# First branch-weight tiles in buffers of their own, and gate tiles returned by another queue

## The chip, the cores and the metric

The kernel runs on one NeuronCore of a Trainium2 chip. The metric is the time of one execution on the device in microseconds (us). TensorE (PE in the profile) multiplies into PSUM, VectorE (DVE), ScalarE (ACT) and GpSimd (POOL) work on tiles, SyncE (SP) issues transfers. Every engine runs its own instruction list in order, and the engines meet in semaphores. Transfers are issued by SyncE and ScalarE from a queue each, and some by GpSimd.

## The reference, cut to what matters

One inference step of a two-layer decoder trunk for 544 token rows (512 of a prompt, 32 of samples), model width 1024, in float32. Each layer:

```
h = RMSNorm(x);  u = h @ W_in        # three branches and three gate logits of width 1024
o_a, o_b, o_c = rwkv7(u), retention(u), hgrn2(u)          # 512 wide each
p = einsum('btcw,cwd->btcd', [o_a, o_b, o_c], W_branch)   # to width 1024
m = sum over c of sigmoid(u_gate[c]) * p[c]
x = x + m @ W_out
x = x + (silu(h2 @ W_gate) * (h2 @ W_up)) @ W_ffn_out     # h2 = RMSNorm(x)
```

The change touches `m`: the projection of the three branches by `W_branch`, its gates, and the border to `m @ W_out`.

## The kernel before, in words

Tokens lie along the free dimension in two halves of 272, channels on the 128 partitions. Products are taken in three parts: each operand is split into a high and a low part (`HH` and `HL`, `OH` and `OL`, ...), and `three_products` issues high x high, high x low and low x high for both halves (line 638), so a weight tile of 128 x 128 costs six matmuls. GpSimd splits weights with two instructions, `tensor_scalar` for the high part (line 496) and `tensor_tensor` for the low part (line 498); ScalarE and VectorE split the rows (`high` at line 1153, `low` at line 1478).

Weights are loaded by SyncE into one of four slots of `W` (`RING_TURNS` says which). The split goes into a buffer ("place") that `SPLIT_TURNS` assigns. Semaphores count the uses of a place: GpSimd may split into it when TensorE has done all earlier uses (`split_used`), and SyncE may load a slot again when GpSimd has split it (`used`) or, in the stages, when TensorE has used it. In the four branch stages of a layer the places are the four rows of `WS`, 512 columns each, and a tile of 1024 columns takes two (halves "a" and "b"); the low part goes back into the slot. From the merge on a place is a pair of a high and a low buffer, in `SW`: place 0 is all of `WS` (1024 columns each), place 1 two buffers of 1024 columns and place 2 two of 512 columns in `BIGR`, which shares its memory with the work space `BIG` of the branches.

Each layer runs the stages (`stage` three times, then `last`), then merge, out, norm, ffn1 and ffn2. Gate logits are computed in the stages, tiles `G0` to `G8` in `last`; the tail of `last` is filled with C0 to C3 and G1 to G8, so G7 and G8 are its last two weight tiles. ScalarE stores each gate tile to DRAM (`GD`) and they come back in the merge as `SG`.

The merge has four turns `i` of six weight tiles, b00, b01, b02, b10, b11, b12 (`MERGE`), 24 matmuls each; b01 means output tile 0 of the turn, branch 1. The tiles go to the places 0, 1, 2, 0, 1, 2. VectorE multiplies each result with its gate (line 1817), adds the three (lines 1819, 1822) and makes the low part of M; ScalarE takes the sigmoid of the gates (line 1384) and the high part of M. Three PSUM tiles serve the six in turn.

SyncE's list in the merge: for each of the six tiles, a load of weights (line 400), then the gate of the same index (line 456). In the first turn the loads of b00, b01 and b02 wait until TensorE has used G6, G7 and G8. Every gate waits for `act_done` and `dve_done`, ScalarE's and VectorE's marks that the branch section has ended, and for its product of the turn before. GpSimd's list: it waits until TensorE has used all four rows of `WS`, splits b00, waits for the two marks, and splits b01 and the rest. ScalarE's list: high parts of the branch outputs, with G8's copy and store between them; then it issues the reload of `X` (2176 KB, line 1378), and goes on to the gates. In the out stage the tile t0 goes to place 0, t1 to place 1.

Of the kernel before, what the change touches and what calls it, by code (L numbers as in the profile page):

```python
# [33 lines left out]
KD = D // P  # L34
# [10 lines left out]
FF_T = 22  # L45
# [100 lines left out]
def in_halves(uses, before):  # L146
# [12 lines left out]
    ("out", KD // 2, [("t0", 0), ("t1", 1)]),  # L159
    ("ffn1", FF_T // 2, [("g0", 0), ("u0", 1), ("g1", 0), ("u1", 1)]),  # L160
    ("ffn2", FF_T, [("t0", 0), ("t1", 1)]),
# [13 lines left out]
def trunk(nc, A, OUT, XD):  # L175
    with ExitStack() as ctx:
# [7 lines left out]
        def blocks_of(v, q):  # L184

            return v[:, q:q + 2].rearrange("p a b -> p (a b)")
# [114 lines left out]
        def carve_split(n):  # L301
# [8 lines left out]
        SW = [tuple(blocks_of(WS, 2 * q) for q in range(2)), (carve_split(1024), carve_split(1024)),  # L310
              (carve_split(512), carve_split(512))]
# [69 lines left out]
        def _(sp):  # L381
# [21 lines left out]
            with sp.Fori(0, DEPTH) as l:  # L403
# [38 lines left out]
                with sp.Fori(0, KD // 2) as i:  # L442
                    for s, use in enumerate(MERGE):
                        if s < 3:
                            tile = tiles_of("last")[s - 3] + "b"
                            sp.wait_ge(split_used[SPLIT_TURNS.place("last", tile)], SPLIT_TURNS.earlier(l, "last", 0, tile) + 2)
                            sp.sem_inc(sp_go, 1)
                        load(l, "merge", i, use, A["w_br"][bass.ds(l * N_GATES + i * 6 + s, 1)], 512)
                        waiting = GD[bass.ds(i * 6 + s, 1)].rearrange("a p n -> p (a n)")

                        sp.wait_ge(act_done, l * 8 + 9)
                        sp.wait_ge(dve_done, l * 8 + 9)
                        sp.sem_inc(sp_go, 1)
                        wait_emptied(sp, l, "merge", i - 1, use)
                        sp.wait_ge(gate_stored, (l * N_GATES + i * 6 + s) * 16 + 32)
                        sp.dma_start(SG[:, s], waiting).then_inc(gate_in[s], 16)
# [23 lines left out]
        def _(pool):  # L480
# [31 lines left out]
            with pool.Fori(0, DEPTH) as l:  # L512
# [82 lines left out]
                pool.wait_ge(split_used[1], SPLIT_TURNS.earlier(l, "merge", 0, "b01") + 1)  # L595
                pool.wait_ge(split_used[2], SPLIT_TURNS.earlier(l, "merge", 0, "b02") + 1)
                pool.wait_ge(split_used[3], (l + 1) * SPLIT_TURNS.total[3] + 1)
                pool.sem_inc(pool_go, 1)
# [4 lines left out]
                for use in MERGE[1:]:  # L603
                    split_weights("merge", 0, use, 512)
# [504 lines left out]
        def _(act):  # L1109
# [50 lines left out]
            with act.Fori(0, DEPTH) as l:  # L1160
# [218 lines left out]
                with act.Fori(0, KD // 2) as i:  # L1379
                    for u in range(2):  # L1380
                        for c in range(3):
                            s = 3 * u + c
                            act.wait_ge(gate_in[s], (l * (KD // 2) + i) * 16 + 16)
                            act.activation(SG[:, s], SG[:, s], ACT.Sigmoid).then_inc(gate_ready, 1)
                        act.wait_ge(m_add, l * KD + 2 * i + u + 2)
                        high(HH[:, bass.ds(2 * i + u, 1)], M[:, bass.ds(2 * i + u, 1)])
                with act.Fori(0, KD // 2) as i:
                    for t in range(2):
                        act.wait_ge(x_ready, X_READY + l * 2 * KD + 2 * i + t + 1)
                        square(2 * l + 1, 2 * i + t, t)  # L1390
# [12 lines left out]
                def high_rows(half, i):  # L1403
                    for t in range(2):

                        act.wait_ge(split_used[t], SPLIT_TURNS.earlier(l, "ffn2", half * (FF_T // 2) + i, f"t{t}") + 1)
                        high(HH[:, t:t + 1], FF[:, bass.ds(2 * i + t, 1)])
# [632 lines left out]
```

## Time and profile before

| | |
|---|---|
| timed, median of 3 | 2852.35 us (2851.53 to 2857.07) |
| profiled execution, its own time | 2857.86 us |
| its span, first to last instruction | 2856.2 us |
| mean granted TensorE clock | 0.972 |
| TensorE matmul busy | 2647.6 us, 93% of the span |
| GpSimd busy | 1372.9 us, 48% |
| VectorE busy | 1129.9 us, 40% |
| ScalarE busy | 683.9 us, 24% |
| mean transfer rate | 82 GB/s |

Busy times are shares of one profiled execution. The chain that ended last goes back from the last instruction to what released each step; an engine's share of it says how much of the span would move with that engine. In a timeline row, "idle before" is how long the engine stood still ahead of the row, and the name behind the arrow is what ended it. The time of a transfer runs from its issue to its landing, so it holds the waiting behind other transfers.

### The profile page before, as it was taken

The numbers are of one execution on the slowest core, as the hardware profiler recorded it, in microseconds if no ns is written. First come the engines' busy times: TensorE is split into PE (matmuls) and PEld (weight loads), VectorE is DVE, ScalarE is ACT, GpSimd is POOL, SyncE is SP. The second block draws the span as 40 slices with busy tenths as digits, with TensorE's granted clock in tenths as the row PEclk, the third lists the DMA queues.
The fourth block names the chain that finished last, engine by engine and source line by source line (L and its number), as shares of the span: only waits on it lengthen the run. The fifth ranks groups of instructions, "written<-read, shape, count | busy, mean of one in ns | idle before, by whom it ended". The sixth has DMA issues, their size and how long they took to land.

```text
span 2856.2 us, 66279 instructions
## 1 busy us (share of the span) xinstructions
PE 2647.6 (93%) x25812; PEld 2504.6 (88%) x25812; DVE 1129.9 (40%) x1758; ACT 683.9 (24%) x1196; POOL 1372.9 (48%) x1179
## 2 busy tenths in 40 slices
PE   5999999999999989999989998999989998999997
PEld 5888888898899989999978888988988998999996
DVE  4524534446245421114445343362462564111244
ACT  3222223223223121102232132232232322111122
POOL 4335345245255645556652452552542564555564
PEclk9999999999999999999989999999999999999998
DMA  5112122122136322222321221221211352222122
GB/s 174 54 62 80 50 70 75 38 80 84 32 93 197 117 67 88 88 59 81 102 85 45 73 77 33 81 85 31 92 57 47 133 176 89 84 87 87 58 75 83
DMA packets 84548, 233.71 MB, mean 82 GB/s; under 512 B 12176, under 2 KB 16288, under 8 KB 83312
## 3 DMA queue, kind: packets, MB, share of 16 engines
q1 hardware_dynamic: 66672, 188.40, 21.3%
q10 hardware_dynamic: 14112, 29.63, 2.7%
q0 software_dynamic: 3552, 12.56, 1.4%
q8 instruction: 170, 2.79, 0.4%
q14 instruction: 42, 0.34, 0.0%
HBM read 198.57 MB, written 31.98 MB: 81 GB/s over the span
## 4 chain that ended last, share of the span: by engine, by line
PE 79%; DVE 8%; PEld 4%; issue 4%; ACT 2%; DMA 1%; POOL 1%; SPq 0%; DVEq 0%; ACTq 0%; PEldq 0%; POOLq 0%
PE psP L638 44%; PE psQ L638 14%; PE psQ L702 9%; PEld psP L638 3%; PE psQ L695 2%; PE psQ L976 2%; PEld psQ L638 1%; PE psQ L949 1%; PE psP L966 1%; PE psP L702 1%; DMA W<-in_w_br 1%; PE psP L960 1%; PE psQ L941 1%; DVE BIG L1586 1%; DVE BIGR L1478 1%
## 5 line engine op out<-in xcount | busy, mean ns | idle before, releaser
L638 PE MATMUL psP<-HH,WS 128*128 128x272 f32 x4256 | 874.4, 303 | 72.1 <-DVE BIGR L1478 20.0
L496 POOL TENSOR_SCALAR WS<-W 128x512 fp32r<-128x512 f32 (+1 forms) x392 | 294.2, 750 | 954.9 <-PEq L632 528.9
L638 PEld LDWEIGHTS psP<-HH,WS 128*128 128x128 f32 x4256 | 657.3, 193 | 107.2 <-issue 61.5
L638 PE MATMUL psP<-HL,WS 128*128 128x272 f32 x2240 | 473.6, 294 | 0.0
L638 PE MATMUL psP<-HH,WR 128*128 128x272 f32 x2240 | 473.2, 293 | 0.0
L498 POOL TENSOR_TENSOR WR<-W,WS 128x512 fp32r<-128x512 f32 x280 | 385.8, 1378 | 23.4
L638 PEld LDWEIGHTS psP<-HL,WS 128*128 128x128 f32 x2240 | 363.1, 194 | 0.0
L638 PEld LDWEIGHTS psP<-HH,WR 128*128 128x128 f32 x2240 | 361.4, 194 | 0.0
L702 PE MATMUL psQ<-BIG 64*64 64x64 f32 (+1 forms) x5696 | 277.8, 233 | 57.8 <-DVE BIG L1649 17.5
L702 PEld LDWEIGHTS psQ<-BIG 64*64 64x64 f32 x5696 | 221.4, 135 | 105.9 <-issue 87.6
L638 PE MATMUL psQ<-HH,BIGR 128*128 128x272 f32 x1760 | 305.5, 287 | 0.0
L638 PE MATMUL psP<-BIGR,WS 128*128 128x272 f32 x1392 | 267.6, 296 | 11.3 <-POOL WS L498 11.3
L638 PEld LDWEIGHTS psQ<-HH,BIGR 128*128 128x128 f32 x1760 | 252.4, 188 | 0.0
L498 POOL TENSOR_TENSOR BIGR<-W,BIGR 128x512 fp32r<-128x512 f32 (+1 forms) x128 | 233.6, 1825 | 10.7
L638 PE MATMUL psQ<-BIGR 128*128 128x272 f32 x1264 | 232.2, 288 | 0.0
L498 POOL TENSOR_TENSOR WS<-W,WS 128x512 fp32r<-128x512 f32 (+1 forms) x112 | 225.6, 2014 | 9.4
L638 PEld LDWEIGHTS psP<-BIGR,WS 128*128 128x128 f32 x1392 | 214.8, 196 | 12.2 <-POOL WS L498 6.6
L1478 DVE TENSOR_TENSOR BIGR<-BIG,HH 128x544 fp32r<-128x544 f32 (+1 forms) x104 | 133.4, 1284 | 179.4 <-ACT HH L1153 179.4
L638 PEld LDWEIGHTS psQ<-BIGR 128*128 128x128 f32 x1264 | 186.9, 188 | 0.1
L496 POOL TENSOR_SCALAR BIGR<-W 128x512 fp32r<-128x512 f32 (+1 forms) x128 | 102.0, 797 | 173.1 <-PEq L632 153.2
L1153 ACT ACTIVATE HH<-BIG 128x544 fp32r (+2 forms) x104 | 68.2, 658 | 333.4 <-PE psQ L638 210.4
L1848 DVE TENSOR_TENSOR UC<-UC,psP 128x544 f32<-128x544 f32 x44 | 31.7, 721 | 278.6 <-ACT UC L1398 278.6
(270 smaller groups left out, 3295.7 us busy)
## 6 DMA issues: line engine op xcount, KB each, us to landing
W<-in_w_stage SPq DMA_DIRECT2D x88, 512.0 KB, 3.7
W<-in_w_f SPq DMA_DIRECT2D x88, 512.0 KB, 3.6
W<-in_w_gate SPq DMA_DIRECT2D x48, 512.0 KB, 4.0
W<-in_w_f SPq DMA_DIRECT2D x88, 256.0 KB, 2.6
gates_waiting<-GB ACTq DMA_DIRECT2D x48, 272.0 KB, 4.1
BIG<-gates_waiting SPq DMA_DIRECT2D x48, 272.0 KB, 2.9
W<-in_w_br SPq DMA_DIRECT2D x48, 256.0 KB, 2.7
W<-in_w_out SPq DMA_DIRECT2D x16, 512.0 KB, 3.6
```

What stands on the lines that cost most here:

```text
L496: pool.tensor_scalar(high, src, 1.0, 0.0, ALU.mult, ALU.add).then_inc(high_part[q], 1)
L498: pool.tensor_tensor(low, src, high, ALU.subtract).then_inc(split[q], 1)
L638: mm = pe.matmul(out[:, a, 0:HT], a_, x_[:, a * HT:(a + 1) * HT], start=(first and n == 0), stop=(last and n == 2))
L695: mm = pe.matmul(b[:, a, 0:HT], weights, src[:, a * HT:(a + 1) * HT], start=True, stop=True)
L702: mm = pe.matmul(out[q], a[q], b[q], start=start, stop=stop, skip_group_check=True)
L941: mm = pe.matmul(b[:, 0, c * P:(c + 1) * P], KTK[n][:, c * P:(c + 1) * P], vt[:, c * P:(c + 1) * P], start=True, stop=True)
L949: mm = pe.matmul(b[:, a], KTK[n][0:DEC, SEQ:SEQ + P], VMB[n][0:DEC, a * 512:(a + 1) * 512], start=True, stop=True)
L960: pe.matmul(o, vt[:, c * P:(c + 1) * P], ATT[n][:, c * P:(c + 1) * P], start=True, stop=(c == 0))
L976: mm = pe.matmul(b[:, 0, c * P:(c + 1) * P], KS[:, c * P:(c + 1) * P], q[:, c * P:(c + 1) * P], start=True, stop=True)
L1153: act.activation(v, src, ACT.Copy).then_inc(rows_high, 1)
L1478: tt(v, src, high, ALU.subtract).then_inc(rows_split, 1)
L1848: tt(halves(SQ[t][:]), halves(SQ[t][:]), pair(b), ALU.mult).then_inc(emptyof("ffn1", f"g{t}"), 1)
```

## The change

Places 0 and 2 of `SPLIT_TURNS` exchange their buffers from the merge on: place 0 is now the pair of 512-column buffers, place 2 is `WS`. In the merge, which keeps the places 0, 1, 2, 0, 1, 2, b00 and b10 so go to the 512-column buffers and b02 and b12 to `WS`. In out, ffn1 and ffn2 the tiles that had place 0 get place 2, which is `WS` as before. GpSimd splits b00 without the wait for all of `WS`, b01 behind the two marks, and b02 to b12 behind the last use of `WS` by G8.

SyncE's first turn is written out: the loads of b00, b01, b02 with their old waits and no gates between them, then, ahead of each of b10, b11, b12, two gates. Its later turns hold loads alone. The gates of turns 1 to 3 are issued by ScalarE, three behind each high part of M of the turn before, and ScalarE waits once that all gates of the layer are in DRAM. The loop on ScalarE is one turn shorter, and the last turn, which issues none, is written behind it.

```diff
--- before.py
+++ after.py
@@ -156,9 +156,9 @@
     ("stage", STAGES - 1, in_halves(tiles_of("stage"), 5)),
     ("last", 1, in_halves(tiles_of("last"), 5)),
     ("merge", KD // 2, [(n, i % 3) for i, n in enumerate(MERGE)]),
-    ("out", KD // 2, [("t0", 0), ("t1", 1)]),
-    ("ffn1", FF_T // 2, [("g0", 0), ("u0", 1), ("g1", 0), ("u1", 1)]),
-    ("ffn2", FF_T, [("t0", 0), ("t1", 1)]),
+    ("out", KD // 2, [("t0", 2), ("t1", 1)]),
+    ("ffn1", FF_T // 2, [("g0", 2), ("u0", 1), ("g1", 2), ("u1", 1)]),
+    ("ffn2", FF_T, [("t0", 2), ("t1", 1)]),
 ])
 
 ROWS = {"H1": 0, "O": KD, "M": KD + 12, "H2": 2 * KD + 12, "FF": 3 * KD + 12}
@@ -307,8 +307,8 @@
         ML = blocks(carve_split(KD * TOK), TOK)
         SG = blocks(BIG[:, at_r[0]:at_r[0] + len(MERGE) * TOK], TOK)
         HL = blocks(carve_split(KD * TOK), TOK)
-        SW = [tuple(blocks_of(WS, 2 * q) for q in range(2)), (carve_split(1024), carve_split(1024)),
-              (carve_split(512), carve_split(512))]
+        SW = [None, (carve_split(1024), carve_split(1024)), tuple(blocks_of(WS, 2 * q) for q in range(2))]
+        SW[0] = carve_split(512), carve_split(512)
 
         RSTD = UB[:, 0:TOK]
         NT = [UB[:, i * TOK:(i + 1) * TOK] for i in (1, 2)]
@@ -439,21 +439,24 @@
                 sp.sem_inc(sp_go, 1)
                 stage(STAGES - 1, True)
 
-                with sp.Fori(0, KD // 2) as i:
+                for s, use in enumerate(MERGE):
+                    if s < 3:
+                        tile = tiles_of("last")[s - 3] + "b"
+                        sp.wait_ge(split_used[SPLIT_TURNS.place("last", tile)], SPLIT_TURNS.earlier(l, "last", 0, tile) + 2)
+                        sp.sem_inc(sp_go, 1)
+                    else:
+                        if s == 3:
+                            sp.wait_ge(act_done, l * 8 + 9)
+                            sp.wait_ge(dve_done, l * 8 + 9)
+                            sp.sem_inc(sp_go, 1)
+                        for g in (2 * s - 6, 2 * s - 5):
+                            sp.wait_ge(gate_stored, (l * N_GATES + g) * 16 + 32)
+                            sp.dma_start(SG[:, g], GD[g]).then_inc(gate_in[g], 16)
+                    load(l, "merge", 0, use, A["w_br"][bass.ds(l * N_GATES + s, 1)], 512)
+                sp.sem_inc(sp_go, 1)
+                with sp.Fori(1, KD // 2) as i:
                     for s, use in enumerate(MERGE):
-                        if s < 3:
-                            tile = tiles_of("last")[s - 3] + "b"
-                            sp.wait_ge(split_used[SPLIT_TURNS.place("last", tile)], SPLIT_TURNS.earlier(l, "last", 0, tile) + 2)
-                            sp.sem_inc(sp_go, 1)
                         load(l, "merge", i, use, A["w_br"][bass.ds(l * N_GATES + i * 6 + s, 1)], 512)
-                        waiting = GD[bass.ds(i * 6 + s, 1)].rearrange("a p n -> p (a n)")
-
-                        sp.wait_ge(act_done, l * 8 + 9)
-                        sp.wait_ge(dve_done, l * 8 + 9)
-                        sp.sem_inc(sp_go, 1)
-                        wait_emptied(sp, l, "merge", i - 1, use)
-                        sp.wait_ge(gate_stored, (l * N_GATES + i * 6 + s) * 16 + 32)
-                        sp.dma_start(SG[:, s], waiting).then_inc(gate_in[s], 16)
                 with sp.Fori(0, KD // 2) as i:
                     for t in range(2):
                         load(l, "out", i, f"t{t}", A["w_out"][bass.ds(l * 8 + i * 2 + t, 1)])
@@ -592,15 +595,15 @@
                     pool.sem_inc(used[s], 1)
 
 
-                pool.wait_ge(split_used[1], SPLIT_TURNS.earlier(l, "merge", 0, "b01") + 1)
-                pool.wait_ge(split_used[2], SPLIT_TURNS.earlier(l, "merge", 0, "b02") + 1)
-                pool.wait_ge(split_used[3], (l + 1) * SPLIT_TURNS.total[3] + 1)
-                pool.sem_inc(pool_go, 1)
                 split_weights("merge", 0, "b00", 512)
 
                 pool.wait_ge(act_done, l * 8 + 9)
                 pool.wait_ge(dve_done, l * 8 + 9)
-                for use in MERGE[1:]:
+                pool.sem_inc(pool_go, 1)
+                split_weights("merge", 0, "b01", 512)
+
+                pool.wait_ge(split_used[3], (l + 1) * SPLIT_TURNS.total[3] + 1)
+                for use in MERGE[2:]:
                     split_weights("merge", 0, use, 512)
                 pool.sem_inc(pool_go, 1)
                 with pool.Fori(1, KD // 2) as i:
@@ -1376,7 +1379,7 @@
                 act.wait_ge(x_stored[0], l * 16 + 16)
                 act.wait_ge(x_stored[1], l * 16 + 16)
                 act.dma_start(X[:], XD).then_inc(x_back, 16)
-                with act.Fori(0, KD // 2) as i:
+                def merged(i, last):
                     for u in range(2):
                         for c in range(3):
                             s = 3 * u + c
@@ -1384,6 +1387,14 @@
                             act.activation(SG[:, s], SG[:, s], ACT.Sigmoid).then_inc(gate_ready, 1)
                         act.wait_ge(m_add, l * KD + 2 * i + u + 2)
                         high(HH[:, bass.ds(2 * i + u, 1)], M[:, bass.ds(2 * i + u, 1)])
+                        for s in () if last else range(3 * u, 3 * u + 3):
+
+                            act.dma_start(SG[:, s], GD[bass.ds((i + 1) * 6 + s, 1)].rearrange("a p n -> p (a n)")).then_inc(gate_in[s], 16)
+
+                act.wait_ge(gate_stored, (l + 1) * N_GATES * 16 + 16)
+                with act.Fori(0, KD // 2 - 1) as i:
+                    merged(i, False)
+                merged(KD // 2 - 1, True)
                 with act.Fori(0, KD // 2) as i:
                     for t in range(2):
                         act.wait_ge(x_ready, X_READY + l * 2 * KD + 2 * i + t + 1)
@@ -1403,7 +1414,7 @@
                 def high_rows(half, i):
                     for t in range(2):
 
-                        act.wait_ge(split_used[t], SPLIT_TURNS.earlier(l, "ffn2", half * (FF_T // 2) + i, f"t{t}") + 1)
+                        act.wait_ge(split_used[SPLIT_TURNS.place("ffn2", f"t{t}")], SPLIT_TURNS.earlier(l, "ffn2", half * (FF_T // 2) + i, f"t{t}") + 1)
                         high(HH[:, t:t + 1], FF[:, bass.ds(2 * i + t, 1)])
 
                 def squares_of(half):
```

## Rows read from the trace of the kernel before

**Rows 1.** The page, chain that ended last, by engine.

```profile
PE 79%; DVE 8%; PEld 4%; issue 4%; ACT 2%; DMA 1%; POOL 1%; SPq 0%; DVEq 0%; ACTq 0%; PEldq 0%; POOLq 0%
```

**Rows 2.** Timeline of TensorE, first layer: start, us, instruction, count, idle before.

```profile
864.30 0.41 PE L638 MATMUL psP<-HH,WR 128*128 128x272 f32 x2
867.28 4.80 PE L638 MATMUL psP<-BIGR,WS 128*128 128x272 f32 x24 [2.58 <-POOL WS L498]
...
874.93 3.17 PE L638 MATMUL psQ<-BIGR 128*128 128x272 f32 x24
881.72 5.81 PE L638 MATMUL psP<-BIGR,WS 128*128 128x272 f32 x24 [3.62 <-POOL WS L498]
...
935.75 3.17 PE L638 MATMUL psQ<-BIGR 128*128 128x272 f32 x24
...
944.78 3.17 PE L638 MATMUL psQ<-BIGR 128*128 128x272 f32 x24
949.31 0.51 PE L638 MATMUL psP<-HH,WS 128*128 128x272 f32 x2 [1.36 <-POOL WS L498]
```

**Rows 3.** Timeline of TensorE, second layer, b00 and b10.

```profile
2277.96 3.29 PE L638 MATMUL psP<-BIGR,WS 128*128 128x272 f32 x24 [2.58 <-POOL WS L498]
...
2289.94 4.81 PE L638 MATMUL psP<-BIGR,WS 128*128 128x272 f32 x24 [2.57 <-POOL WS L498]
```

**Rows 4.** Windows at b10, out: length, busy by engine, PEclk, DMA share, GB/s.

```profile
881.00:887.00 6.00, 5.28 (x23) 5.28 (x24) 0.74 (x1) 2.01 (x4) 4.60 (x5) 0.50 0.51 154
949.00:955.00 6.00, 5.69 (x45) 5.70 (x46) 4.22 (x4) 0.66 (x1) 4.02 (x3) 1.00 0.35 94
```

**Rows 5.** Chain in order of time, b10's load in both layers: start, us.

```profile
867.38 11.38 DMA W<-in_w_br
...
2278.05 9.04 DMA W<-in_w_br
```

**Rows 6.** Timeline of SyncE's queue: gate 0, b02, gate 2, gate 3.

```profile
862.56 0.34 SPq L456 DMA_DIRECT2D BIG<-gates_waiting  x1
...
865.15 0.33 SPq L400 DMA_DIRECT2D W<-in_w_br  x1
866.01 0.33 SPq L456 DMA_DIRECT2D BIG<-gates_waiting  x1
...
868.17 0.33 SPq L456 DMA_DIRECT2D BIG<-gates_waiting  x1
```

**Rows 7.** DMA issues: b02, g2, g3, X; second layer g2, X; us to landing.

```profile
W<-in_w_br SPq DMA_DIRECT2D x1, 256.0 KB, 4.4
...
BIG<-gates_waiting SPq DMA_DIRECT2D x1, 272.0 KB, 8.5
...
BIG<-gates_waiting SPq DMA_DIRECT2D x1, 272.0 KB, 11.3
...
X<-x_waiting ACTq DMA_DIRECT2D x1, 2176.0 KB, 12.1
...
BIG<-gates_waiting SPq DMA_DIRECT2D x1, 272.0 KB, 4.2
...
X<-x_waiting ACTq DMA_DIRECT2D x1, 2176.0 KB, 10.0
```

**Rows 8.** Line 1378, X's reload: ns per issue (min/median/max), first, last start.

```profile
L1378 ACTq DMA_DIRECT2D X<-x_waiting x2: 336/336/336, 866.2 to 2276.9; - x2
```

**Rows 9.** Timeline of GpSimd: splits of first b00, last b12, out t0.

```profile
865.19 0.62 POOL L496 TENSOR_SCALAR WS<-W 128x512 fp32r<-128x512 f32 x1 [15.57 <-PEq L632]
...
939.21 0.62 POOL L496 TENSOR_SCALAR BIGR<-W 128x512 fp32r<-128x512 f32 x1 [1.03 <-PEq L632]
...
945.68 1.05 POOL L496 TENSOR_SCALAR WS<-W 128x1024 fp32r<-128x1024 f32 x1 [4.14 <-DMA W<-in_w_out]
```

**Rows 10.** Timeline of VectorE, second turn, first layer.

```profile
899.98 1.35 DVE L1817 TENSOR_TENSOR UC<-BIG,psP 128x544 f32<-128x544 f32 x2 [0.38 <-ACT BIG L1384]
902.79 0.72 DVE L1817 TENSOR_TENSOR UC<-BIG,psQ 128x544 f32<-128x544 f32 x1 [1.46 <-PE psQ L638]
```

## The prediction

> **What bounds the kernel now.** I read the page first: TensorE carries 79% of the chain that ended last [rows 1]. So the change can earn only where TensorE stands still or its clock is low. The diff touches the merge stage of the two layers and the border to the out stage behind it. There I read TensorE's own timeline, then asked each gap what ended it, then the queues.
>
> In the first layer TensorE ends the last gate tile G8 at 864.7 (864.30 + 0.41), waits 2.58 us for b00, does b00, b01 and b02, waits 3.62 us for b10, and from then on runs tile on tile until the last turn's b12 ends at 947.95 (944.78 + 3.17) [rows 2]. The second layer repeats it with gaps of 2.58 and 2.57 us [rows 3]. GpSimd's split ends each of them. Between b12 and the first out tile stands one more gap of 1.36 us [rows 2].
>
> A gap can cost more than itself. After the 3.62 us the granted clock is 0.50, the lower of its two levels (1.2 GHz), for 6 us [rows 4], and b10's 24 matmuls take 5.81 us where b02's take 3.17: 2.6 us lost [rows 2]. After the first gap b00 takes 4.80: 1.6 lost. In the second layer b00 takes 3.29, so that gap cost nothing more, and b10 takes 4.81: 1.6 lost [rows 3]. Three of four such gaps paid, 1.6 to 2.6 us.
>
> What b10 waits for is its landing: the chain shows its load from 867.38 for 11.38 us, to 878.76, and in the second layer from 2278.05 for 9.04 us, to 2287.09 [rows 5]. On the same queue b02, issued at 865.15, lands after 4.4 us, at 869.55; gate 2, issued at 866.01, after 8.5, at 874.5 [rows 6, 7]. I read X as the cause: ScalarE issues its reload (2176 KB) at 866.2 and 2276.9 [rows 8], and it lands after 12.1 and 10.0 us [rows 7], at 878.3 and 2286.9, each time just ahead of b10. While it runs, SyncE's queue brings in gate 2 and b10, 528 KB, in 9.2 us; as X ends, gate 3 (868.17 + 11.3 = 879.5) follows b10 by 0.7 us [rows 6, 7]. From b10's landing to TensorE's start it is 3.0 us (878.76 to 881.72), GpSimd's work.
>
> **The change part by part.** *b00 early.* b00 goes to 512-column buffers of its own, so GpSimd needn't wait until G8 has left WS, for which it stood idle 15.57 us [rows 9]. It now waits for G7's first half alone, used ahead of the whole of G8 (48 matmuls, 6 us at twice b02's 3.0), so b00 is ready before 862 and starts behind G8 at 864.7. b01 loads when G7 is used (about 859) and splits behind the section marks, after which gate 0 went at 862.56 [rows 6]. b02 still waits for G8: issued no earlier, it lands at about 869.6, takes the same 3.0 us on GpSimd, and runs from 872.5 to 875.5 instead of to 878.1. That is 2.6 us sooner, and b10 takes them back: TensorE waits from 875.5.
>
> *The order on SyncE's queue.* Gate 0, issued at 862.56, and gate 1 ran ahead of b02 and X [rows 6]. Now both stand behind b02 and ahead of b10: the queue reads b02, g0, g1, b10 where it read b02, g2, b10, with b02 and X issued as before. One gate transfer more is ahead of b10. While X ran the queue moved gate 2 and b10; it will move gate 0 and gate 1, and b10 follows by the 0.7 us that gate 3 showed [rows 7]. Cost: I take +0.65 us per layer. Bounds: X took 10.0 us in one layer and 12.1 in the other, so b10 may come up to 2.1 us to either side in a layer. TensorE's idle time ahead of b10 grows to about 7 us (second layer: 5), and the clock's price there may grow from 1.6 towards 2.6 or not: 0 to 1.0, I take 0.25 per layer.
>
> *Gates of later turns on ScalarE's queue.* Eighteen loads per layer leave SyncE; ScalarE issues them in threes behind the high part of M. One issue takes 336 ns [rows 8], three 1.0 us, and at the end of a turn that delays table load, sigmoid and VectorE's product. The product of b00 ends at 900.66 (899.98 and half of 1.35), and TensorE needs that PSUM tile empty when b02 of the turn has ended, 902.79 [rows 10]: cover 2.1 us, so it costs nothing unless an issue holds ScalarE for over 0.7 us. The loads are needed half a turn later, three tiles of 3.0 us, and X has gone by then. The row gives no loss and no gain, since TensorE is back to back there. The Trainium skill (DMA: Bandwidth & Descriptors, Issuing engines are not separate DMA queues) says that transfers from different issuers share the same 16 engines and that a second issuer saves issue time alone. By that rule too this part earns nothing, which speaks against the half of the change that spreads loads over two queues; the trace, where X from ScalarE holds up SyncE's loads, agrees.
>
> *The exchanged buffers at the border to out.* This part costs. Places 0 and 2 of the split turns are exchanged, so WS belongs to b02 and b12, and the first out tile t0 still goes to WS. Before, t0 followed b10, long used, and GpSimd began as t0's weights landed, at 945.68. Now t0's split must wait until TensorE has used b12 of the last turn, 947.95. A buffer that TensorE lets go starts GpSimd 0.29 us later (b02 of the last turn ends at 935.75 + 3.17 = 938.92, the split into its buffer starts at 939.21); from the split's start to TensorE's it is 3.63 us (945.68 to 949.31) [rows 2, 9]. So t0 starts at 947.95 + 0.29 + 3.63 = 951.87 instead of 949.31: +2.56 per layer. Nothing hides it: TensorE has no other work there, and the out stage behind it is TensorE's. Queued behind on GpSimd is t1's split, 3.6 us of the same size beside t0's 6 us of matmuls: covered.
>
> *The clock at out.* The gap grows from 1.36 us, after which the clock stayed at 1.00 [rows 4], to 3.9: longer than the gaps of which three in four paid. Bounds 0 and 2.6; I take 2.1 per layer, between the two prices seen.
>
> *The sum.* Per layer 0.65 + 0.25 + 2.56 + 2.1 = 5.56, twice: 11.1 us. The profiled execution took 2857.86 us (span 2856.2 and 1.7 around it), 5.5 over the timed median of 2852.35 and beside the slowest of the three, 2857.07; the sum is a difference, so I add it to the median: **2863.5 us**, +0.39%.
>
> **The rivals.** *No fall of the clock at out.* One gap of 2.58 us left the clock alone [rows 3]. Then each layer pays 2.56, and 0.65 if b10 is late: +5.1 to +6.4, 2857.5 to 2858.7. That is about 0.2% (5.7 us), within which a measurement of this kernel can't tell a change from none. For it: that gap. Against it: 3.9 us is longer than any gap that paid. The Trainium skill (TensorE: Matmul & The Clock Gate, Part 1) calls the lower level the default, from which activity releases the array; by that rule this rival would have next to no chance and the time would be the forecast's. The trace agrees in three gaps of four.
>
> *Faster: b10 gets in ahead of X.* If g0, g1 and b10 passed before X fills the engines (b10 landing near 872, in b02's 4.4 us), b10 would follow b02 without a gap: at 875.5 instead of 881.72, and 2.6 of clock; in the second layer, three tiles and a short wait behind G8 (2275.4), near 2285 instead of 2289.94, and 1.6. That is 15.3 us, less 2 x (2.56 + 2.1) = 9.3 at out: -6.0, 2846.3. The turning point is a gain of 9.3: b10 early in the first layer alone, 8.8, isn't enough. For it: in the second layer gate 2 landed in 4.2 us [rows 7]. Against it: b10, 1.1 us behind X, took 9.04 there, and now stands one transfer further back.
>
> *ScalarE becomes the bound of the turns.* If an issue there held it 0.85 us, each of three turn ends in a layer would lose 0.45: 2.7 us more, 2866. Against it: 336 ns in the row.
>
> *b00 doesn't start earlier*, its split waiting for something else: the time stays the forecast's, since b10 decides.
>
> **How the numbers follow.** Forecast 0.66 (with b00 late in it), no fall 0.22, b10 early 0.06, ScalarE 0.06. The likeliest case reaches from +4.3 us (2 x 3.2, no clock price, one X short by 2.1) to +15.7 (2 x (2.56 + 2.6 + 0.65 + 1.0) and one X long). The range, 2853 to 2869, takes in the no-fall case with X short in both layers (5.1 - 4.2 = +0.9) and the likeliest one's upper end with a microsecond for the spread of the timed runs; the early b10 stays out. Slower by over 0.2%: forecast and ScalarE, 0.72; within: no fall, 0.22; faster: 0.06.
>
> **What would show it.** Right: b00 directly behind G8; b10 landing 0.5 to 1 us behind X, gates 0 and 1 before it; a gap of 5 to 7 us ahead of b10; a gap of 3.9 us ahead of out, ended by GpSimd's split into WS, which waited for TensorE; granted clock 0.50 in the first out tile; turns 2 to 4 back to back. Wrong: b10 landing while X runs; an out gap under 2 us; TensorE waiting on ScalarE or VectorE inside the turns.

## The result, and the profile after

The changed kernel took 2857.06 us (median of 22 runs, 2851.66 to 2861.91), the kernel before on the same chip 2852.07 us (22 runs, 2844.29 to 2857.07). The ratio is 1.0018, with a 95% interval from 1.0011 to 1.0025: 5.0 us slower (3.1 to 7.1), where +11.1 was forecast and 2863.5 us as the time. The direction was right and the time lies inside the range of 2853 to 2869, but the size was forecast more than twice too large. The time also lies beside the 2857.5 to 2858.7 of the rival in which the clock doesn't fall; that is chance, since the clock did fall (below).

The two profiled executions don't carry this difference: the one of before took 2857.86 us, the one of after 2854.31 (span 2852.6 us). The kernel before was therefore profiled a second time (experiment e7), and the table behind the experiments takes means over several profiles whose code in that stretch is the same or nearly so.

TensorE's timeline after, first layer, answers to [rows 2]:

```profile
868.79 6.28 PE L641 MATMUL psP<-BIGR 128*128 128x272 f32 x48 [0.57 <-DVE BIGR L1489]
874.92 3.29 PE L641 MATMUL psQ<-BIGR,WS 128*128 128x272 f32 x24
883.30 6.93 PE L641 MATMUL psP<-BIGR 128*128 128x272 f32 x41 [5.09 <-POOL BIGR L501]
...
945.18 3.18 PE L641 MATMUL psQ<-BIGR,WS 128*128 128x272 f32 x24
952.60 0.82 PE L641 MATMUL psP<-HH,WS 128*128 128x272 f32 x2 [4.23 <-POOL WS L501]
```

and in the second layer, where [rows 3] had an idle time of 2.57 us ahead of b10:

```profile
2286.11 3.31 PE L641 MATMUL psP<-BIGR 128*128 128x272 f32 x13 [5.55 <-POOL BIGR L501]
...
2355.47 0.82 PE L641 MATMUL psP<-HH,WS 128*128 128x272 f32 x2 [4.23 <-POOL WS L501]
```

b00 starts 0.57 us behind G8 and not 2.58, and what ends the wait is now VectorE's low rows. b10 has 5.09 and 5.55 us of idle time ahead of it. Between b12 and out stand 4.23 us in place of 1.36. GpSimd's timeline shows where they come from, as [rows 9] did for before:

```profile
948.65 1.04 POOL L499 TENSOR_SCALAR WS<-W 128x1024 fp32r<-128x1024 f32 x1 [6.71 <-PEq L635]
949.78 2.68 POOL L501 TENSOR_TENSOR WS<-W,WS 128x1024 fp32r<-128x1024 f32 x1
```

b12 ends at 945.18 + 3.18 = 948.36. The split of t0 stands idle for 6.71 us until then, starts 0.29 us later, and TensorE starts 3.95 us behind that. The windows over the border (length, busy time by engine, PEclk, DMA share, GB/s) answer to the second of [rows 4], where the clock was 1.00:

```profile
952.00:956.00 4.00, 3.40 (x15) 3.41 (x16) 2.29 (x3) 0.66 (x1) 3.51 (x3) 0.50 0.40 131
956.00:960.00 4.00, 4.00 (x25) 4.00 (x25) 0.00 (x0) 0.00 (x0) 0.83 (x1) 0.69 0.39 130
960.00:964.00 4.00, 4.00 (x34) 4.00 (x34) 0.72 (x1) 0.66 (x1) 2.15 (x2) 1.00 0.00 1
```

All of that costs time. What makes the sum smaller lies where nothing was forecast, in ffn2. A turn there is two tiles of 24 matmuls, and ScalarE, GpSimd and VectorE make the operands of the next turn beside it. Here is one tile t0 of before, all engines (start, us):

```profile
1384.61 0.66 ACT L1153 ACTIVATE HH<-BIG 128x544 fp32r x1 [2.65 <-PE psQ L638]
1384.75 0.62 POOL L496 TENSOR_SCALAR WS<-W 128x512 fp32r<-128x512 f32 x1 [1.41 <-PE psQ L638]
...
1385.42 0.73 DVE L1478 TENSOR_TENSOR BIGR<-BIG,HH 128x544 fp32r<-128x544 f32 x1 [1.49 <-ACT HH L1153]
1385.45 1.84 POOL L498 TENSOR_TENSOR WS<-W,WS 128x512 fp32r<-128x512 f32 x1
...
1387.48 0.51 PE L638 MATMUL psP<-HH,WS 128*128 128x272 f32 x2
...
1390.90 0.66 ACT L1153 ACTIVATE HH<-BIG 128x544 fp32r x1 [2.65 <-PE psQ L638]
```

and the same of after:

```profile
1388.02 0.66 ACT L1156 ACTIVATE HH<-BIG 128x544 fp32r x1 [2.47 <-PE psQ L641]
1388.08 0.62 POOL L499 TENSOR_SCALAR WS<-W 128x512 fp32r<-128x512 f32 x1 [1.15 <-PE psQ L641]
...
1388.79 1.30 POOL L501 TENSOR_TENSOR WS<-W,WS 128x512 fp32r<-128x512 f32 x1
1388.83 1.84 DVE L1489 TENSOR_TENSOR BIGR<-BIG,HH 128x544 fp32r<-128x544 f32 x1 [1.31 <-ACT HH L1156]
...
1390.72 0.52 PE L641 MATMUL psP<-HH,WS 128*128 128x272 f32 x2
...
1394.16 0.66 ACT L1156 ACTIVATE HH<-BIG 128x544 fp32r x1 [2.50 <-PE psQ L641]
```

TensorE's release of t0's buffer starts both ScalarE and GpSimd. In before GpSimd follows ScalarE by 0.14 us, VectorE's subtraction begins 0.03 us ahead of GpSimd's, takes 0.73, and GpSimd's takes 1.84. In after GpSimd follows by 0.06 us, its subtraction begins 0.04 us ahead, takes 1.30, and VectorE's takes 1.84. A turn takes 6.29 us there (1384.61 to 1390.90) and 6.11 to 6.14 here, and there are 22 turns in each of two layers. TensorE needs the results of both subtractions. The later one ends almost equally soon in either kernel, 2.68 us behind ScalarE's start in before (1385.45 + 1.84 = 1387.29) and 2.65 in after (1388.83 + 1.84 = 1390.67). But in before TensorE starts the tile 0.19 us behind GpSimd's end (1387.48), in after 0.05 us behind VectorE's (1390.72), directly behind the matmuls of the tile ahead. So only 0.03 us of the 0.17 lie in the ends; no run separates the reason of the rest. The Trainium skill (SBUF — State Buffer, SBUF: two separate sides) says that VectorE with two operands from SBUF and GpSimd share a pair of ports, that whichever starts first holds it for its whole instruction, and that the other one stands. The trace agrees but for some 0.15 us: the second to start takes 1.84 us each time, the first 0.73 or 1.30, where standing until the first ends and then taking its own time would make 2.00 and 1.99.

### The profile page after: what moved, and what is told of

Read it like the earlier page. It is cut to its first block, busy times and chain, and to the rows that moved or that the text cites. A ratio compares the mean times of both kernels' runs of the same rounds, so it can differ in the third digit from the quotient of the medians.

```text
span 2852.6 us, 66139 instructions
## 1 busy us (share of the span) xinstructions
PE 2641.4 (93%) x25812; PEld 2504.2 (88%) x25812; DVE 1167.8 (41%) x1758; ACT 682.6 (24%) x1194; POOL 1355.5 (48%) x1179
## 4 chain that ended last, share of the span: by engine, by line
PE 82%; DVE 10%; issue 3%; ACT 2%; DMA 1%; POOL 0%; DVEq 0%; SPq 0%; ACTq 0%; PEldq 0%; POOLq 0%
PE psP L641 46%; PE psQ L641 15%; PE psQ L705 9%; PE psQ L698 2%; PE psQ L979 2%; PE psQ L952 1%; PE psP L969 1%; DVE UC L1480 1%; DMA W<-in_w_br 1%; PE psP L705 1%; PE psP L963 1%; PE psQ L944 1%; DVE BIG L1597 1%; DVE BIGR L1489 1%; DVE BIG L1622 1%
## 5 line engine op out<-in xcount | busy, mean ns | idle before, releaser
L501 POOL TENSOR_TENSOR WR<-W,WS 128x512 fp32r<-128x512 f32 x280 | 385.9, 1378 | 23.4
L1489 DVE TENSOR_TENSOR BIGR<-BIG,HH 128x544 fp32r<-128x544 f32 (+1 forms) x104 | 170.9, 1644 | 130.5 <-ACT HH L1156 130.5
L501 POOL TENSOR_TENSOR WS<-W,WS 128x512 fp32r<-128x512 f32 (+1 forms) x112 | 209.4, 1869 | 9.3
L641 PE MATMUL psP<-BIGR,WS 128*128 128x272 f32 x1008 | 213.2, 294 | 0.0
L641 PE MATMUL psQ<-BIGR 128*128 128x272 f32 x880 | 181.4, 287 | 0.0
L641 PE MATMUL psP<-BIGR 128*128 128x272 f32 x1072 | 165.3, 292 | 11.8 <-POOL BIGR L501 10.6
L641 PEld LDWEIGHTS psP<-BIGR,WS 128*128 128x128 f32 x1008 | 162.5, 194 | 0.0
L641 PEld LDWEIGHTS psP<-BIGR 128*128 128x128 f32 x1072 | 147.8, 192 | 12.6 <-POOL BIGR L501 11.1
```

The costliest lines, as they stand in the source:

```text
L501: pool.tensor_tensor(low, src, high, ALU.subtract).then_inc(split[q], 1)
L641: mm = pe.matmul(out[:, a, 0:HT], a_, x_[:, a * HT:(a + 1) * HT], start=(first and n == 0), stop=(last and n == 2))
L1489: tt(v, src, high, ALU.subtract).then_inc(rows_split, 1)
```

## The experiments

Eighteen runs were made. Ratios are to the kernel before, on the same chip in the same job; e7 and e13 to e16 were profiled once and not timed against it. A diff line with "+" stands in the experiment, one with "-" in the kernel it starts from.

**e1: the border to out.** From the changed kernel; t0 of out takes place 1, long used, and t1 takes WS.

```
-    ("out", KD // 2, [("t0", 2), ("t1", 1)]),
+    ("out", KD // 2, [("t0", 1), ("t1", 2)]),
```

> The changed kernel with one line more: in the out stage t0 goes to place 1 and t1 to place 2, so the first out tile no longer waits for b12 of the last turn. Theory (the border to out is the change's cost, 4.23 us of gap and 2.65 us of lower clock per layer): the gap ahead of out falls to 1.4 to 1.8 us, the granted clock stays at 1.00 in the first out tile, and from out's first matmul to the norm's sum it takes 53.0 us again where the changed kernel took 55.6. That is 5 to 5.5 us less per layer: 10 to 11 us under the changed kernel, about 2846, 5 to 6 us under the kernel before (ratio 0.998). Rival (the border costs little, the change's cost lies in gates that return by ScalarE's queue): the time stays within 2 us of the changed kernel, 2855 to 2859.

2845.7 us, ratio 0.9983 (0.997 to 0.9996): 10.0 us under the changed kernel by the two ratios (0.0035 of 2851). The idle time at the border is 1.45 us, and from out to norm2's sum it takes 53.0 us instead of 55.6.

```profile
943.82 0.51 PE L641 MATMUL psP<-HH,BIGR 128*128 128x272 f32 x2 [1.45 <-POOL BIGR L501]
```

So the border costs what the forecast said, within the intervals: 10.0 against 9.3 (2 x (2.56 + 2.1)).

**e2: X in eight pieces.** From the changed kernel; X comes back in pieces of 272 KB, one behind each half turn of the merge.

```
-                act.dma_start(X[:], XD).then_inc(x_back, 16)
...
                         high(HH[:, bass.ds(2 * i + u, 1)], M[:, bass.ds(2 * i + u, 1)])
+                        act.dma_start(X[:, bass.ds(2 * i + u, 1)], XD[:, bass.ds(2 * i + u, 1)]).then_inc(x_back, 16)
...
-                dve.wait_ge(x_back, l * 16 + 16)
+                dve.wait_ge(x_back, l * 128 + 128)
```

> The changed kernel, with the reload of X in eight pieces of 272 KB, one behind each half turn of the merge, instead of one transfer of 2176 KB at the merge's start. Theory (b10 waits for X, not for the gates ahead of it): b10 lands about 3 us after its issue instead of 10.6 and 11.2, the gap of 5.1 and 5.6 us ahead of b10 falls under 1 us and the 1.6 us of lower clock behind it with it: 6 to 7 us less per layer, 12 to 14 us under the changed kernel, about 2844. Rival (gates 0 and 1 ahead of b10 on SyncE's queue, or GpSimd, hold it): the gap stays above 3 us and the time within 4 us of the changed kernel. Second rival (the pieces crowd the weights of the later turns): b10's gap goes, but TensorE waits in turns 2 to 4, and nothing is won.

2844.38 us, ratio 0.9976 (0.9962 to 0.999): 12.0 us under the changed kernel, counted as before (so too below). Ahead of b10 TensorE no longer stands still in the first layer (873.16, directly behind b02), and 0.47 us in the second. X is what holds b10 back. Its load still takes 5.3 and 5.6 us (issues at 865.14 and 2264.57), not the 3 expected, and TensorE now waits 0.82 and 1.36 us for VectorE's product ahead of b10 of the second turn (892.33 and 2292.80): a small part of the second rival.

```profile
869.69 3.35 PE L641 MATMUL psQ<-BIGR,WS 128*128 128x272 f32 x24
873.16 6.29 PE L641 MATMUL psP<-BIGR 128*128 128x272 f32 x48
```

**e3 and e4: each half of the change alone.** From before; e3 takes the exchanged places, the new buffers and GpSimd's waits, e4 the lists of SyncE and ScalarE alone.

> The kernel before with the first part of the change alone: places 0 and 2 exchanged, b00 split early; SyncE brings all gates, one behind each weight tile, as before. Theory (the border pays, and b10 waits for X in either order): b00 starts behind G8, b10 starts within 1.5 us of where the kernel before starts it, the gap ahead of out is 4.2 us with the lower clock behind it: +5 us per layer in the stretch from G8's end to the norm behind out, +4 to +10 us in all. In ffn2 a turn takes 6.12 us as in the changed kernel and not 6.29 if the exchanged place 0 and 2 set it (9 us less in the two layers, which is then in the total), and 6.29 if the other part or the program's layout does. Rival (the order of the gates decides b10): b10 comes 1 us or more later than in the changed kernel, counted from G8's end.

> The kernel before with the second part alone: gates of the first turn behind b02, two ahead of each later load, gates of later turns issued by ScalarE; places as before. Theory: b00 waits for WS 2.6 us as before, b10 comes 0 to 0.7 us later than in the kernel before, the gap ahead of out is 1.36 us, turns 2 to 4 stay back to back: within 2 us of the kernel before, 2850 to 2854. In ffn2 a turn takes 6.29 us as in the kernel before if the places set it, 6.12 if this part or the layout does. Rival (ScalarE's issues hold up the turns): TensorE waits for ScalarE or VectorE at turn ends, 3 us or more over the kernel before.

e3: 2856.81 us, ratio 1.0015 (1.0 to 1.0031); b00 starts after 0.57 us, the border to out shows 4.24, a turn of ffn2 takes 6.11 to 6.14. e4: 2852.27 us, 1.0007 (0.9994 to 1.002); the border shows 1.55 and 1.49, a turn of ffn2 6.29. The buffers carry the loss and the gain, and the gates are worth nothing that can be measured. My reading then was that the number of the place, and with it the semaphore, sets who starts first in ffn2. Four runs took that up.

**e5 and e6: the place of t0 in ffn2 alone.** e5 is before with t0 in place 2, e6 the changed kernel with t0 back in place 0.

```
-    ("ffn2", FF_T, [("t0", 0), ("t1", 1)]),
+    ("ffn2", FF_T, [("t0", 2), ("t1", 1)]),
```

> The kernel before, in which alone t0 of ffn2 goes to split place 2 (its 512-column buffers and its two semaphores) and not to place 0; out and ffn1 stay as they were. Theory (the place's number, that is its semaphore, sets whether GpSimd's subtraction of t0's low weights or VectorE's subtraction of the low rows starts first): a turn of ffn2 takes 6.12 us and not 6.29, so two layers of 24 turns give back about 8.5 us: about 2843.5 us, ratio 0.997. Rival (the order of start is inherited from the stage ahead, ffn1, which here keeps place 0): turn 6.29, no change, 2852.

> The changed kernel, in which alone t0 of ffn2 goes back to split place 0, whose buffers are here those that the change cut out anew. Theory (the place's number sets who starts first): turn 6.29 us, 8.5 us longer than the changed kernel: about 2865, ratio to before 1.0045. Rival (order inherited from ffn1, which keeps place 2, or set by the buffer's address): turn 6.12, about 2857, ratio 1.002.

(The texts say 24 turns; there are 22.) e5: 2841.93 us, 0.9973 (0.9961 to 0.9985), a turn 6.11: as the theory had it. e6: 2853.76 us, 1.0016 (1.0003 to 1.0028), a turn 6.11: against it. Place 0 alone isn't what makes the turn slow. Both kernels also have some two dozen more instructions in GpSimd's list ahead of ffn2, and one more in each of its turns.

**e7: before again.** A second profile.

> The kernel before, unchanged, for a second profile of it. Theory: the order of ffn2 belongs to the kernel, not to the execution: turn 6.29 us again; the out border again 1.4 to 1.6 us of idle, b10's idle time 2.6 to 3.6 us. The first profile was 5.5 us above the median of its kernel, so stretches may be some us shorter here. Rival (ffn2's turn differs from execution to execution): another turn.

2851.14 us. The turn of ffn2 is 6.29 to 6.30 again, so the order of start belongs to the kernel. Ahead of b10 TensorE idles 1.88 and 1.69 us, not 3.62 and 2.57: this wait differs from execution to execution.

**e9 and e10: the semaphores exchanged.** In either kernel the semaphores of places 0 and 2 change roles; no instruction moves.

```
+        high_part, split, split_used = ([v[2], v[1], v[0], v[3]] for v in (high_part, split, split_used))
```

> The kernel before, in which the three semaphores of split place 0 are exchanged with those of place 2; buffers, order and instructions stay. In the ffn2 stage of before GpSimd starts t0's high weights 0.14 us behind ScalarE's high rows, in the changed kernel 0.06, though both are released by the same semaphore. Theory (which semaphore it is sets that delay): 0.06 here, GpSimd's subtraction starts ahead of VectorE's, turn 6.12 us, ratio to before 0.997. Rival (something else of the program sets it, such as where the loop stands among GpSimd's instructions): 0.14, turn 6.29, ratio 1.000.

> The changed kernel with the same exchange, so that t0 of out, ffn1 and ffn2 use again the semaphores that they used before. Theory (the semaphore sets GpSimd's delay): 0.14, turn 6.29, ratio to before about 1.0048 (the changed kernel's 1.0018 and 8.5 us). Rival (something else of the program): 0.06, turn 6.12, ratio 1.0018.

e9: 2851.94 us, 1.0003 (0.9988 to 1.0018), 0.13 to 0.15 us and 6.30. e10: 2856.46 us, 1.0025 (1.0012 to 1.0038), 0.06 and 6.12 to 6.14. The semaphore falls too. e9, all engines:

```profile
1288.67 0.66 ACT L1154 ACTIVATE HH<-BIG 128x544 fp32r x1 [2.66 <-PE psQ L639]
1288.82 0.62 POOL L497 TENSOR_SCALAR WS<-W 128x512 fp32r<-128x512 f32 x1 [1.41 <-PE psQ L639]
1289.48 0.72 DVE L1479 TENSOR_TENSOR BIGR<-BIG,HH 128x544 fp32r<-128x544 f32 x1 [1.49 <-ACT HH L1154]
1289.52 1.83 POOL L499 TENSOR_TENSOR WS<-W,WS 128x512 fp32r<-128x512 f32 x1
```

**e11: GpSimd made late.** The changed kernel with t0's high weights in ffn2 by two instructions.

```
+                if ph == "ffn2" and use == "t0":
+                    pool.tensor_scalar(high[:, 0:32], src[:, 0:32], 1.0, 0.0, ALU.mult, ALU.add)
+                    pool.tensor_scalar(high[:, 32:512], src[:, 32:512], 1.0, 0.0, ALU.mult, ALU.add).then_inc(high_part[q], 1)
...
```

> The changed kernel, in which GpSimd makes t0's high weights in ffn2 by two instructions (32 and 480 columns) in place of one, so that its subtraction starts later, behind VectorE's; VectorE's work is as it was. Theory (who of GpSimd and VectorE starts first decides who takes 1.84 us): VectorE's low rows of t0 0.73 us, GpSimd's low weights 1.84, turn 6.29 us or a little more, 8 to 12 us longer than the changed kernel, ratio to before 1.0045 to 1.006. Rival (the order is a sign of the faster turn, not its cause): turn 6.12 to 6.15, ratio 1.002.

2864.97 us, 1.0052 (1.0034 to 1.007): 9.7 us over the changed kernel. In its timeline GpSimd's subtraction now starts 0.11 us behind VectorE's, which takes 0.73 us:

```profile
1294.74 0.66 ACT L1160 ACTIVATE HH<-BIG 128x544 fp32r x1 [2.65 <-PE psQ L645]
...
1295.55 0.73 DVE L1493 TENSOR_TENSOR BIGR<-BIG,HH 128x544 fp32r<-128x544 f32 x1 [1.49 <-ACT HH L1160]
1295.66 1.76 POOL L505 TENSOR_TENSOR WS<-W,WS 128x512 fp32r<-128x512 f32 x1
...
1301.04 0.66 ACT L1160 ACTIVATE HH<-BIG 128x544 fp32r x1 [2.65 <-PE psQ L645]
```

A turn is 6.29 to 6.30 us. GpSimd's subtraction ends 2.68 us behind ScalarE's start, as in before, and TensorE starts 0.19 us behind it. The order of start is the cause of the longer turn; by the turns it is worth 7.7 us, and the timed 9.7 agree within their interval. What shifts GpSimd by 0.08 us in before was still open.

**e13 to e17: GpSimd's loop moved in its list.** In e13 and e14 the kernel before makes the high weights of t1 (or of t0 and t1) of out by two instructions, so its ffn2 loop stands one (two) instructions later; e15 and e16 do the same to the changed kernel; e17 times e13.

```
+                if ph == "out" and use in ('t1',):
+                    pool.tensor_scalar(high[:, 0:512], src[:, 0:512], 1.0, 0.0, ALU.mult, ALU.add)
+                    pool.tensor_scalar(high[:, 512:1024], src[:, 512:1024], 1.0, 0.0, ALU.mult, ALU.add).then_inc(high_part[q], 1)
...
```

> The kernel before, in which GpSimd makes the high weights of t1 of out by two instructions of 512 columns each and not by one of 1024, so that its ffn2 loop stands one instruction later in its program; ffn2 itself stays. Theory (where the loop stands in GpSimd's program sets its start of 0.14 or 0.06 us behind ScalarE): 0.06 and a turn of 6.12 us here or in the next run. Rival (it doesn't): 0.14 and 6.29 in both.

> The same with t0 and t1 of out, two instructions later, where the loop of the changed kernel stands. Theory: 0.06 and a turn of 6.12 us. Rival: 0.14 and 6.29.

> The changed kernel with t1 of out by two instructions, its ffn2 loop one instruction later. Theory: one of this and the next run may show 0.14 and a turn of 6.29 us. Rival (the position doesn't matter): 0.06 and 6.12 in both.

> The changed kernel with t0 and t1 of out by two instructions, its ffn2 loop two instructions later. Theory: as in the run ahead of it. Rival: 0.06 and 6.12.

> The kernel of the run before_shift1 (before, with GpSimd's ffn2 loop one instruction later), timed. Theory (the shift alone gives what the changed kernel gained in ffn2): 24 turns of two tiles in each of two layers, 0.17 us each: some 8 us, ratio 0.997, as in the run that moved t0 of ffn2 to place 2. Rival (the turn gets shorter but the time is given back, by the two instructions in out or elsewhere): 0.999 to 1.000.

e13, all engines in ffn2, whose code is that of before:

```profile
1293.06 0.66 ACT L1157 ACTIVATE HH<-BIG 128x544 fp32r x1 [2.47 <-PE psQ L642]
1293.12 0.62 POOL L500 TENSOR_SCALAR WS<-W 128x512 fp32r<-128x512 f32 x1 [1.15 <-PE psQ L642]
1293.83 1.29 POOL L502 TENSOR_TENSOR WS<-W,WS 128x512 fp32r<-128x512 f32 x1
1293.87 1.83 DVE L1482 TENSOR_TENSOR BIGR<-BIG,HH 128x544 fp32r<-128x544 f32 x1 [1.31 <-ACT HH L1157]
...
1299.17 0.66 ACT L1157 ACTIVATE HH<-BIG 128x544 fp32r x1 [2.47 <-PE psQ L642]
```

One instruction further on, GpSimd follows ScalarE by 0.06 us and the turn is 6.11; with two (e14) it is 0.07 and 6.13 to 6.14. The changed kernel keeps 0.06 to 0.07 in both, one profile each (2852.86 and 2861.02 us; in the second the border to out grew to 4.9 us). Timed, e17 is 2845.59 us, ratio 0.9981 (0.9968 to 0.9994): 5.4 us, under the 7.5 that 44 turns of 0.17 make, which lies within its interval. Counted in the instruction records of the traces, the loop of the changed kernel stands not two but one instruction later than that of before, where that of e13 stands: three more of address arithmetic ahead of the merge, two fewer at its start. So an instruction more ahead of the loop is enough, and of the five places that the runs had (0, 1, 2, 3 and some 24 instructions behind before's) only before's is slow. That it is the place as such, and not something else that the insertion changes, is argued and not shown. In the five profiles of kernels with it or made late (before, e4, e7, e9, e11) the ffn2 stage takes 144.4 to 145.8 us, in all others 140.0 to 143.0.

**e12: b10 ahead of the gates.** The changed kernel with each load of b10, b11 and b12 issued ahead of its two gates; b10 goes out 0.40 us ahead of X in the first layer (865.37 and 865.77).

```
+                    load(l, "merge", 0, use, A["w_br"][bass.ds(l * N_GATES + s, 1)], 512)
+                    if s >= 3:
                         for g in (2 * s - 6, 2 * s - 5):
...
-                    load(l, "merge", 0, use, A["w_br"][bass.ds(l * N_GATES + s, 1)], 512)
```

> The changed kernel, in which SyncE issues b10, b11 and b12 each ahead of the two gate transfers that stand before it, so that b10 goes some 1.1 us earlier, about when X is issued or just ahead of it. Theory (b10 is held because its packets come behind those of X): b10 lands some 3 to 5 us after its issue as b02 does, the idle time ahead of it falls from 5.1 us to under 1, and 10 to 12 us go: ratio 0.998. Rival 1 (the forecast's term, each gate ahead costs b10 0.65 us): two gates, 1.3 us a layer earlier, some 3 to 4 us in all with the clock, ratio 1.0005. Rival 2 (X holds all queues whatever came first): no change, 1.0018.

2850.21 us, 0.9999 (0.9985 to 1.0013): 5.4 us under the changed kernel, half of what the theory gave. Its timeline of TensorE and its chain in order of time (start, us, what):

```profile
870.93 2.07 PE L642 MATMUL psQ<-BIGR,WS 128*128 128x272 f32 x12
873.71 1.78 PE L642 MATMUL psQ<-BIGR,WS 128*128 128x272 f32 x12 [0.70 <-DVE BIGR L1490]
878.07 7.81 PE L642 MATMUL psP<-BIGR 128*128 128x272 f32 x48 [2.58 <-DVE UC L1829]
```

```profile
865.85 10.50 DMA BIG<-gates_waiting
...
876.37 0.67 ACT BIG L1388
...
877.22 0.73 DVE UC L1829
...
878.07 2.12 PE psP L642 x13
```

b10's weights are there in time, and the wait goes to the next thing that X holds: gate 0 lands after 10.50 us, its sigmoid and product follow, and only then is b00's PSUM tile free for b10. b10's load itself takes 3.46 us, as the theory had it.

**e8 and e18: the remedies together.** e8 is the changed kernel with e1 and e2; e18 is before with e2 and e13 and nothing of the change.

> The changed kernel with both remedies: t0 of out in place 1 and t1 in place 2 (removes the wait at the border from merge to out, which cost 11.4 us by the runs), and the rows X brought back in eight pieces, one after each half turn of merge (removes the wait ahead of b10, 12.7 us). Theory (two separate costs that add): 2857 - 24 = about 2833 us, ratio 0.9933. Rival (they overlap: the clock lost at one place is lost anyway at the other): 2844, ratio 0.9975.

> That kernel with X brought back in eight pieces as well, and nothing of the change: no buffers of its own, gates on SyncE's queue. Theory (the change itself is worth little beside its side effects): the idle time ahead of b10 (1.7 to 3.6 us in the profiles of before) goes, with its clock some 2 to 4 us a layer, so 5 us beside the shift: ratio 0.995, level with the changed kernel with both remedies (0.9945). Rival (b00's early start and the gates on ScalarE's queue are worth something of their own once the remedies are in): 0.997, slower than that kernel by 0.2%.

e8: 2834.31 us, ratio 0.9945 (0.993 to 0.996), the fastest kernel of the study; of the 24 us expected 20.8 came (0.9945 against 1.0018). e18: 2839.51 us, 0.9967 (0.9954 to 0.9979). With X out of the way the change with e1's remedy comes out about 0.2% ahead of before, as the rival had it, but the two intervals overlap: not shown. X in pieces and the shift together make before faster by 0.3%.

## Why the prediction was half right

The stretch that the forecast spoke of, from G8's end to norm2's sum, compares well over profiles: 12 layers in six of kernels that have it as before (before, e5, e7, e9, e13, e17), 10 in five that have it as after (after, e6, e10, e11, e15); e13, e15 and e17 differ there in t1's split alone. Per layer, in us:

| term | forecast | mean before | mean after | measured |
|---|---|---|---|---|
| G8's end to b10's start (before: 11 layers) | +0.65 | 14.53 | 15.31 | +0.8 |
| from there to the merge's end | +0.25 | 64.2 | 65.1 | +0.8 |
| idle time at out | +2.56 | 1.44 | 4.23 | +2.8 |
| out to norm2's sum | +2.1 | 53.0 | 55.6 | +2.65 |
| sum | +5.56 | | | +7.1 |
| ffn2 | 0 | 145.1 | 141.3 | -3.8 |

(ffn2 from the first tile that waited for VectorE to the end of its last; the mean of 10 layers with the slow turn and 14 with the fast one. In e5's second layer, left out of the first row, b10 follows b02 without a wait.) By these means the two layers make +14.1 - 7.7 = about +6.5 us; the timed runs say +5.0 with 7.1 at the end of their interval.

*The step that failed* is that the sum had no term behind out. The change part by part costs the exchanged places 0 and 2 at the border to out and says nothing of ffn1 and ffn2, whose tiles g0, g1 and t0 they move too. The gain there, 7.7 us, isn't a property of the change: by e9 and e10 it isn't the semaphores, and e13 has it without the change, by one instruction more in GpSimd's list ahead of the loop. Why that is worth 0.08 us of GpSimd's start wasn't tried and stays open. Nothing in the trace of before named it. But that trace showed a VectorE and a GpSimd instruction starting 0.03 us apart, with one of the two taking 1.84 us instead of 1.30: a coin that any change could turn, and worth 0.27% of the time, more than the 0.2% within which the forecast saw no change.

*The border to out* was right as a mechanism, by e1: t0's split waits for b12, and 0.29 us after its release it starts. Its size was low: from the split to TensorE it took 3.95 us and not 3.63, since GpSimd's subtraction took 2.68 us (949.78) beside VectorE's sums where in before it took 2.37 (946.81), and the clock cost 2.65 a layer. *No fall of the clock at out* is refuted: the window at 952 shows 0.50, and from out to norm2's sum it took 55.5 to 55.8 us in each of the ten layers, against 52.97 to 53.02 in the twelve. In e2, e3, e12 and e16, which wait as long there but differ in merge or out, it took 54.3 to 55.8: the fall came in every layer, its price varies.

*b10* came 0.8 us later by the means, as forecast (0.65), but single layers of before spread from 13.2 to 17.0, so the agreement to a tenth is luck. X as its cause is shown by e2. That one gate transfer more does it isn't: e3 has b10 15.0 and 15.4 us behind G8 with the gates still in their old order. The landing was predicted at 0.5 to 1 us behind X; it came at 870.38 + 10.64 = 881.02, 0.2 us behind (X from 869.76 for 11.05 us). X is issued 1.54 us behind G8's end in both profiles; in all 22 layers b10 lands 0.16 to 0.47 us behind X, and X took 10.2 us by the mean in before and 11.3 in after: b10 comes later because X takes longer, and not by a transfer's place in the queue; what makes X longer wasn't tried. The price of the clock there was 0.8 and not 0.25, since the forecast took before's from a profile in which both layers paid. From b10's start to the merge's end it takes 63.4 to 63.6 us in eight of the twelve layers of before, so these paid nothing for the clock; two took 65.0 to 65.1 and two 66.2 to 66.3, and all ten of after 64.9 to 65.3.

```profile
869.26 0.34 SPq L454
...
869.72 0.38 SPq L454
...
870.38 10.64 DMA W<-in_w_br
```

The rows (chain of after, gates 0 and 1, then b10) show the order that was forecast. X's row among the transfers of that stretch (KB, us to landing):

```profile
X<-x_waiting ACTq DMA_DIRECT2D x1, 2176.0 KB, 11.0
```

*The rival "b10 gets in ahead of X"* didn't come: in no layer of the changed kernel does b10 pass X. Its price of 15.3 us, with gates 0 and 1 ahead of X too, wasn't run as such: e12, with b10 alone ahead, gained 5.4 on the changed kernel, because gate 0 was the next thing late, and e2, with X out of the way of all three, 12.0. *ScalarE as issuer* cost nothing that can be measured: e4 is 1.0007 with 1 inside its interval, and *b00 early* came as described.

## What to carry to other kernels

Where a change moves the start of an engine's instructions, look through every stage for two engines that start within some hundredths of a microsecond of each other and slow each other down; it can turn there, for reasons that have nothing to do with the change, and a pair of kernels should be compared with that held equal. A large transfer whose data is needed late belongs in pieces behind the small ones needed now: taking one small load ahead of it only moves the wait to the next small one. And a second profile of the kernel before is worth more than a closer reading of the first: its wait ahead of b10 was 3.62 us in one and 1.88 in the other, and a forecast that takes its prices from one profile takes over what was chance in it.

## What the runs showed of the hardware that was not expected

GpSimd's answer to a release of TensorE for t0 came 0.06 to 0.07 us behind ScalarE's or 0.13 to 0.15 us, constant through a loop, with the same instructions and the same semaphore, by one instruction more or less ahead of the loop (before against e13); for t1 it was 0.05 us in both. With VectorE's subtraction (0.73 us) and GpSimd's (1.30 us) starting 0.02 to 0.04 us apart, the later one took 1.8 to 1.9 us, whichever it was. TensorE started the tile 0.18 to 0.19 us behind the end of the pair where GpSimd ended last (before, e9, e11) and 0.05 to 0.06 where VectorE did (after, e1, e13). And a load of 256 KB issued 0.6 to 1.2 us behind a transfer of 2176 KB on another queue landed 0.16 to 0.47 us behind that one's landing, in each of 22 layers.
